# Merge stage of a two-block network: who begins the weight transfers, and where the modulation's reductions stand

## What was changed

The transfers of chunks 4 to 49 of the stage are no longer in SP's queue but in ACT's: behind the high part of chunk n, ACT waits for POOL's low part of chunk n-1 and begins the transfer of chunk n+2. SP keeps the rows. The rows stand six to a tile: two behind the first branch, three behind the second, one behind the third, none behind the fourth.

```diff
     def send(self, sp, upto):
         for n in range(self.sent, min(upto, NCHUNKS)):
-            last = n - RING
-            if last in self.place:
-                sp.wait_ge(self.lo_made, self.place[last] + 1)
-            elif last >= 0:
-                sp.wait_ge(self.used, last + 1)
-            sp.dma_start(self.ring[:, n % RING, :], self.source(n)).then_inc(self.arrived[n % RING], 16)
+            self.transfer(sp, n)
         self.sent = max(self.sent, upto)
+    def transfer(self, eng, n):
+        last = n - RING
+        if last in self.place:
+            eng.wait_ge(self.lo_made, self.place[last] + 1)
+        elif last >= 0:
+            eng.wait_ge(self.used, last + 1)
+        eng.dma_start(self.ring[:, n % RING, :], self.source(n)).then_inc(self.arrived[n % RING], 16)
+    def leave(self, upto):
+        first, self.sent = self.sent, max(self.sent, upto)
+        return range(first, self.sent)
...
-    def hi(self, nc, act, upto):
+    def hi(self, nc, act, upto, left=()):
...
                 nc.scalar.activation(self.high(n), self.chunk(n), ACT.Copy).then_inc(self.hi_made, 1)
+                if n + 2 in left:
+                    self.transfer(act, n + 2)
...
+        def rows_before(i):
+            return 6 * (i // 4) + (0, 2, 5, 6)[i % 4]
...
                 stream.send(sp, n0 + RING)
+                left.append(stream.leave(n0 + 48 + RING - 1))
...
                 for t in range(1, 48):
-                    stream.send(sp, n0 + RING + max(45 * t // 48 + 1, min(t + 2, 4)))
                     if t < 4:
                         sp.wait_ge(S("branch_low"), 10 + 2 * t)
                     else:
                         sp.wait_ge(S("ada"), 2 * (t - 3))
                     sp.dma_start(rows_of(t), A["ada"][layer, t, :, :]).then_inc(S(f"rows{t % 4}"), 16)
-                stream.send(sp, n0 + 48 + RING - 1)
...
-                    for t in range(min(48, 48 * i // 29), min(48, 48 * (i + 1) // 29)):
+                    for t in range(rows_before(i), rows_before(i + 1)):
```

More of the change, by code:

```diff
@@ L1698, in rows_of @@
             return ROWS[t % 4]
+        def rows_before(i):
+            return 6 * (i // 4) + (0, 2, 5, 6)[i % 4]
+        left = []
         S, other = stage()
@@ L1756, in branch_high @@
                     nc.scalar.activation(BH[:, b, :], BR[:, b, :], ACT.Copy).then_inc(S("branch_high"), 1)
-                stream.hi(nc, act, n0 + 3)
+                stream.hi(nc, act, n0 + 3, left[0])
                 for b in range(8):
@@ L1768, in _ @@
                     nc.scalar.activation(GATE[:, i % 3, :], PS[:, i % 4 if i else 7, :], ACT.Sigmoid, bias=par_col("b_gate", 8 * (i % 4) + i // 4)).then_inc(S("gate"), 1)
-                    stream.hi(nc, act, splits_ahead(i))
+                    stream.hi(nc, act, splits_ahead(i), left[0])
                     if i >= 4 and i % 4 == 0:
@@ L1780, in _ @@
                 nc.scalar.activation(MH[:, 7, :], MG, ACT.Copy).then_inc(S("merged_high"), 1)
-                stream.hi(nc, act, n0 + 48 + 2)
+                stream.hi(nc, act, n0 + 48 + 2, left[0])
             @block.vector
```

## The program it belongs to

```
proj   = einsum('bsnc,ncd->bsnd', branches, w_o_branch[l])   # 4 branches of width 512 to 1024
gates  = sigmoid(merge + b_gate[l])                          # merge: a slice of x @ w_in[l], 4 x 1024
merged = sum(gates * proj, axis=branch)
out    = merged @ w_out[l]
...
mod_x = silu(c) @ w_ada[i] + b_ada[i]      # second block: the modulation, 6 x 1024 outputs,
mod_c = silu(c_ctx) @ w_ada[i] + b_ada[i]  # for two vectors c and c_ctx
```

## The kernel as it stood

| | us |
|---|---|
| median of 3 runs | 3280.11 (3276.11 to 3282.70) |
| time of the profiled execution | 3281.99 |
| its span in the trace | 3280.2 |
| PE busy | 3126.8 (95%) |
| DVE busy | 1514.1 (46%) |
| POOL busy | 1480.8 (45%) |
| ACT busy | 1167.7 (36%) |

### Its profile

The page is one execution under the profiler, slowest core; times in us unless marked ns, Lnnn a source line. Parts: engine busy times, 40 slices in busy tenths (PEclk is TensorE's granted clock), DMA queues, the critical chain, the costliest instruction groups (busy, mean ns, idle before and its releaser), DMA issues. The chain is left out here.

```text
span 3280.2 us, 51573 instructions
## 1 busy us (share of the span) xinstructions
PE 3126.8 (95%) x21064; PEld 2497.9 (76%) x21064; DVE 1514.1 (46%) x2359; ACT 1167.7 (36%) x1916; POOL 1480.8 (45%) x793
## 2 busy tenths in 40 slices
PE   8899999999898999999998998999999999899999
PEld 6785686887678756868876766888888876678887
DVE  7642284999666322949996365300100024520000
ACT  6325433422262344353223544322122234532221
POOL 4433553454344235535453366344234435645454
PEclk9999999999999999999999999999999999999999
DMA  3011132655220121325552200111121110022222
GB/s 135 9 35 64 52 109 71 212 199 192 88 65 3 41 71 49 112 91 198 202 183 91 89 14 27 58 63 60 58 71 65 61 66 33 20 84 97 96 97 97
DMA packets 76843, 281.28 MB, mean 86 GB/s; under 512 B 8640, under 2 KB 8640, under 8 KB 76096
## 3 DMA queue, kind: packets, MB, share of 16 engines
q1 hardware_dynamic: 76608, 277.98, 25.3%
HBM read 275.85 MB, written 2.10 MB: 85 GB/s over the span
## 5 line engine op out<-in xcount | busy, mean ns | idle before, releaser
L131 POOL TENSOR_TENSOR lows<-ring,highs 128x1024 fp32r<-128x1024 f32 x374 | 942.7, 2522 | 1494.5 <-ACT highs L123 1447.2
L155 PE MATMUL ps<-x_high,highs 128*128 128x512 f32 x2064 | 821.5, 398 | 42.3 <-ACT highs L123 24.2
L158 PE MATMUL ps<-x_low,highs 128*128 128x512 f32 x2064 | 807.8, 391 | 0.0
L123 ACT ACTIVATE highs<-ring 128x1024 fp32r<-128x1024 f32 x374 | 395.2, 1057 | 703.1 <-PE ps L155 344.8
L155 PEld LDWEIGHTS ps<-x_high,highs 128*128 128x128 f32 x2064 | 389.6, 189 | 146.9 <-issue 52.2
L158 PEld LDWEIGHTS ps<-x_low,highs 128*128 128x128 f32 x2064 | 389.7, 189 | 81.2 <-issue 3.6
L1817 DVE CUSTOM_DVE_ANT_0 BR<-BR 128x1024 f32<-128x1024 f32 x144 | 295.8, 2054 | 6.8
L2921 DVE TENSOR_TENSOR hidden_scratch<-ps,hidden_scratch 128x512 f32<-128x512 f32 x44 | 30.4, 692 | 546.1 <-PE ps L2167 537.6
L751 PE MATMUL ps<-x_high,lows 128*128 128x512 f32 x1024 | 252.9, 389 | 0.0
L751 PEld LDWEIGHTS ps<-x_high,lows 128*128 128x128 f32 x1024 | 192.2, 188 | 39.9
L2795 DVE SCALAR_TENSOR_TENSOR BR<-ps,mod,BR 128x512 f32<-128x512 f32 x72 | 47.4, 662 | 361.9 <-PE ps L167 361.9
(11 more groups left out here) (454 smaller groups left out, 5433.9 us busy)
## 6 DMA issues: line engine op xcount, KB each, us to landing
ring<-in_w SPq DMA_DIRECT2D x408, 512.0 KB, 3.5
BR<-in_ada SPq DMA_DIRECT2D x72, 512.0 KB, 3.6
merging<-in_ada SPq DMA_DIRECT2D x24, 512.0 KB, 3.5
X<-in_xT SPq DMA_DIRECT2D x4, 512.0 KB, 7.0
X<-in_memT SPq DMA_DIRECT2D x2, 1024.0 KB, 5.8
BR<-in_cond SPq DMA_DIRECT2D x4, 512.0 KB, 4.5
out<-BR SPq DMA_DIRECT2D x8, 256.0 KB, 4.5
cst<-in_cst SPq DMA_DIRECT2D x1, 1408.0 KB, 6.5
```

What stands on the lines that cost most here:

```text
L123: nc.scalar.activation(self.high(n), self.chunk(n), ACT.Copy).then_inc(self.hi_made, 1)
L131: nc.gpsimd.tensor_tensor(self.low(n), self.chunk(n), self.high(n).bitcast(F32), ALU.subtract).then_inc(self.lo_made, 1)
L155: mm = nc.tensor.matmul(ps, high, xhigh, start=start, stop=False)
L158: nc.tensor.matmul(ps, high, xlow, start=False, stop=False)
```

## On the chip

Change in run time: +0.63%.

| kernel | median, us | ratio to before, 95% interval |
|---|---|---|
| before | 3280.32 (4 runs) | |
| after | 3300.14 (4 runs) | 1.0063 [1.0051, 1.0076] |

The forecast was 3302, with a range of 3286 to 3318. The two stages take the time.

A forecast was written before the change was run, and what follows sets the result against it. DVE's unbroken chain of 246.3 us bounds each stage; 0.4 + 5.0 + 0.5 + 4.3 = 10.2 us a layer, 20.4 for two, plus 1 for clock; 3282.0 + 21.4 = 3303.4, less 1.9 gives 3301.5. Range 3286 to 3318.

The forecast's parts named there:

- First half worth nothing by itself: Chunk transfers begun by ACT instead of SP: gain on the path 0, as no PE gap comes from ACT's chunk waits.
- The price of ACT's issues: 46 transfer issues on ACT, hidden except ahead of DVE's first reduction: +0.4 us (0 to 0.9).
- (a) Tile 0: Six rows instead of 4 ahead of tile 0's last sum: high part at 618.2, new PE gap of 5.4 us at chunk 9.
- (b) The wait ahead of the low part: DVE waits for ACT's high part in each tile: 0.72 more for tiles 0 to 6, +5.0 us a layer.
- Does PE then make DVE wait too? No: A tile costs DVE 21.6 + 6s = 33.5 us, PE 32.6, so DVE stays the slower one.
- s: Time one POOL subtraction adds to DVE's chain: 1.88 us each over 43 before, at most 2.07; 1.98 assumed after the change.
- The chain's working: DVE's stage work summed from rows, products with sums, low parts and 80.7 us of stalls: 245.6 of 246.3 us measured.
- (c) Stalls: POOL's subtractions fall onto DVE's reductions more often: s = 1.98, +4.3 us a layer, at most +8.2.
- The chain decides: DVE's chain, 10.2 us longer per layer, ends at 849.2, later than the last tile's bound, and sets the stage's end.
- the second bound: Last tile, now six rows instead of two: last sum ends at 831.4 + 7s, 845.3 for s = 1.98.
- Clock: A longer PE gap may lower the granted clock behind it: 1 us added.
- The rivals: Same, subtractions miss reductions, s below 1.56: 0.11; faster, s below 0.61: 0.05; much slower, ACT waits for POOL: 0.08.

The follow-up runs named there:

- the light tail: Changed kernel with the last tile's rows cut from six to two, the other four put behind the last branch of tiles 2 to 5; 3279.58 us, 0.9992.
- the fast order: Also "three rows behind": changed kernel with few rows ahead of a tile's last branch, three behind it, 2, 0, 0, 0 in the last tile; 3258.63 us, 0.9929.
- two rows behind: Changed kernel with rows 2, 1, 1, 2 in tiles 0 to 6, the last tile kept at 2, 3, 1, 0; 3289.53 us, 1.0032.

## Afterwards

### Why the prediction was right, and where it was not

- **First half worth nothing by itself: right.** The old rows with ACT's transfers gave 1.0002. That agrees with the rule named there from the Trainium skill, DMA: Bandwidth & Descriptors, section "Issuing engines are not separate DMA queues". Where the row order leaves SP's chunks late, though, the move saved 9 us: what it saves is then not the issue but the wait ahead of it in SP's queue.
- **The price of ACT's issues: too high.** 0.4 us were put ahead of the first reduction. It stands 21.25 us from the start in both kernels (592.68 - 571.43, and 593.32 - 572.07 after). The issue runs beside the copy:

```profile
599.88 1.06 ACT L131 ACTIVATE highs<-ring 128x1024 fp32r<-128x1024 f32 x1 [3.64 <-PE ps L165]
599.90 0.33 ACTq L116 DMA_DIRECT2D ring<-in_w  x1
```

- **(a) Tile 0: right.** Its high part was put at 618.2, 46.8 from the start; it came at 46.2. The gap of 5.4 us was 4.67.
- **(b) The wait ahead of the low part: the size for ACT alone is right, but it is not what DVE waited for.** 0.72 a tile was put on; tile 0 shows 0.79. In the other tiles the wait was for PE's next branch product, 11.0 us in six times.
- **"Does PE then make DVE wait too? No": this step failed.** DVE's tile was put at 33.5 us against PE's 32.6. Measured, tiles 3 to 6 are 32.9 to 33.0 apart, and DVE waits 1.4 to 1.8 us in each ahead of the low part, some 0.7 more than ACT's high part alone costs it: its own tile is some 32.2 us, shorter than PE's. s was 1.8 there and not 1.98, and on that the "No" hung; and PE had been held back at tile 0.
- **The chain's working: right only by luck.** It gave 245.6 of 246.3 us, but two errors cancel. The last row of a group takes 643.64 to 646.06, 2.42 us and not 2.53, which is 3 us too much over 28 groups. And two of the tiles' low parts met a subtraction too, 2.9 us each instead of 0.7, which is 4.4 us that the sum leaves out:

```profile
643.64 1.23 DVE L1817 CUSTOM_DVE_ANT_0 BR<-BR 128x1024 f32<-128x1024 f32 x1
...
646.06 0.69 DVE L1804 TENSOR_TENSOR ps<-ps,BR 128x512 f32<-128x512 f32 x1
```

```profile
L1789 DVE TENSOR_TENSOR merged_low<-BR,merged_high 128x512 fp32r<-128x512 f32 x8 | 9.9, 1235 | 0.7 <-ACT merged_high L1780 0.7
```

  Two readings beside it were off as well: the reduction of the earlier trace rows did not end as the subtraction ended (604.05) but 1.08 us later, nearly its own 1.22; and the DMA engines were at 55 and 54%, not 56.
- **(c) Stalls: mis-sized, with the wrong sign.** 4.3 us more were put on. The reductions took 2.4 us less, and the low parts 3.2 less (6.7 instead of the 9.9 that the kernel before shows for its eight). s was 78.3 / 43 = 1.82.
- **"The chain decides": wrong for the same reason; the second bound did.** The last tile's bound was 831.4 + 7s, that is 273 from the start at s = 1.88. Measured: 276.0, where 2.5 us are chunk 9 at the lower clock. With two rows in the last tile instead of six (the light tail) it is 267.8.
- **Clock: under-estimated.** 1 us was put on for both layers. Chunk 9 lost 2.5 us in the first layer, and what stands behind the last gap (18 matmuls and the end of the stage) took 6.95 us (849.50 to 856.45, granted clock 0.65, so mostly at 1.2 GHz) where it had been 4.72; in the second layer 6.95 where it had been 6.31.

Predicted per layer: 10.2 and 0.5 for the clock; measured, up to the last gap's end, 8.4 and 7.8, and another 2.2 and 0.6 behind it. That is 19.0 us; the spans differ by 18.1, and the rest lies in small differences elsewhere. So the 3302 came as near as it did in part by luck: the loss is the last tile and the clock, with tile 0's gap in place of four others, where the prediction had one long chain. The rivals did not come: s stayed above 1.56, and ACT waited once for POOL, 4.1 us, which PE did not see.

What the prediction did not see is that the same 48 rows in another order could be 22 us faster than before. It took DVE's unbroken chain for full. The chain was full, but of stalls and with rows in the wrong places: the fast order has 191.7 us of reductions instead of 197.8, 5.5 us of low parts instead of 9.9, and lets PE run through.

### What to carry over

When two engines are both nearly full, filler work on one should stand behind the result that the others wait for, not ahead of it: with the same rows, and transfers begun by ACT, the last high part came at 258 to 276 us by their order alone. The rule is not enough by itself: two kernels that both kept rows behind the last branch and two in the last tile, with single rows placed otherwise, ran at 0.9929 and 1.0013 of the time before. Work out the last round by itself, since less work follows that could hide filler in it (six rows there cost some 8 us a layer, two left PE a last gap of 0.23 us), and a gap early in the stage for what it does to the clock behind it. Moving transfers out from behind another engine's waits gives nothing where they were in time, but it allows an order in which they would not have been.

### What was not expected of the hardware

- Behind the gap of 4.7 us PE was granted 0.72 in the 10 us that hold its restart, a mean between the levels of 2.4 and 1.2 GHz, and a chunk of 24 matmuls took 7.9 us instead of 5.44. Behind the gaps of 1.5 to 1.9 us of the kernel before, the stage's clock was 1.00; behind 2.15 to 2.17 us it was once lowered and once not.
- ACT began a transfer 0.02 us after the start of its copy, in 0.33 us, and the copy beside it took 1.06 us; the 48 copies of the stage took 1.04 to 1.07 us.
- A reduction beside a subtraction of POOL costs some 2.07 us (3.29 us instead of 1.22, seldom up to 3.4), and by order alone the sum of these stalls went from 75 us (three rows behind: 191.7 - 96 x 1.22) to 88 us (two rows behind: 205.4 - 96 x 1.22), for the same 43 subtractions.
